# State space layer: products summed on GpSimd, transposed on TensorE, and scanned in one go

**Trace summary.** One profiled execution on the slowest core, in us unless ns is written; L12 is line 12 of the kernel. 1 busy time (PEld: TensorE's weight loads), 2 busy tenths in 40 slices (PEclk: granted clock), 3 DMA queues, 4 the chain that ended last, 5 costly groups with the idle time before them and its releaser, 6 DMA issues.

```text
span 3219.0 us, 52392 instructions
## 1 busy us (share of the span) xinstructions
PE 3145.1 (98%) x19570; PEld 2742.7 (85%) x19570; DVE 2044.2 (64%) x3811; ACT 1054.8 (33%) x2049; POOL 1417.5 (44%) x1185
## 2 busy tenths in 40 slices
PE   8999999989999999999999999999999999999998
PEld 8898989979998888878888888988889888888886
DVE  4757575755679312487777775555553777777766
ACT  3545454541123211232222221544341422222221
POOL 5434344423249233665555544411104755555533
PEclk9999999999999999999999999999999999999999
DMA  7211102052101211111111111000003011111111
GB/s 196 76 55 45 60 28 69 22 190 70 50 4 21 61 41 51 66 53 52 52 52 52 52 52 62 8 20 17 14 12 105 27 53 52 52 52 52 52 51 54
DMA packets 180105, 173.35 MB, mean 54 GB/s; under 512 B 50043, under 2 KB 162875, under 8 KB 179771
## 3 DMA queue, kind: packets, MB, share of 16 engines
q1 hardware_dynamic: 179838, 170.72, 16.8%
q10 hardware_dynamic: 96, 0.26, 0.0%
HBM read 156.97 MB, written 19.23 MB: 55 GB/s over the span
## 4 chain that ended last, share of the span: by engine, by line
PE 62%; DVE 2%; ACT 1%; issue 1%; POOL 1%; POOLq 0%; DVEq 0%; ACTq 0%
PE banks L2602 16%; PE banks L78 13%; PE banks L80 13%; PE banks L79 13%; PE banks L3419 2%; PE banks L3396 1%; PE banks L214 1%; PE banks L3353 0%; PE banks L3354 0%; POOL x L182 0%; PE banks L3335 0%; PE banks L3362 0%; POOL rstd L177 0%; ACT x L198 0%; PE banks L2229 0%
## 5 line engine op out<-in xcount | busy, mean ns | idle before, releaser
L2839 DVE TENSOR_TENSOR x<-x,banks 128x512 f32<-128x512 f32 x784 | 521.8, 687 | 240.2 <-PE banks L2602 230.3
L78 PE MATMUL banks<-winbuf_hi,xt_hi 128*128 128x256 f32 x1024 | 302.5, 295 | 12.2 <-ACT qkn L920 5.4
L80 PE MATMUL banks<-winbuf_hi,xt_lo 128*128 128x256 f32 x1024 | 290.4, 284 | 0.0
L79 PE MATMUL banks<-winbuf_lo,xt_hi 128*128 128x256 f32 x1024 | 290.3, 283 | 0.0
L78 PEld LDWEIGHTS banks<-winbuf_hi,xt_hi 128*128 128x128 f32 x1024 | 196.4, 192 | 33.3 <-issue 16.0
L78 PE MATMUL banks<-h1t_hi,f1w_buf_hi 128*128 128x512 f32 x512 | 199.5, 390 | 1.6 <-issue 1.6
L78 PE MATMUL banks<-h3t_hi,f2w_buf_hi 128*128 128x512 f32 x512 | 199.4, 390 | 1.6 <-issue 1.6
L80 PE MATMUL banks<-h1t_hi,f1w_buf_lo 128*128 128x512 f32 x512 | 199.2, 389 | 0.0
L80 PE MATMUL banks<-h3t_hi,f2w_buf_lo 128*128 128x512 f32 x512 | 199.2, 389 | 0.0
L79 PE MATMUL banks<-h3t_lo,f2w_buf_hi 128*128 128x512 f32 x512 | 199.2, 389 | 0.0
L79 PE MATMUL banks<-h1t_lo,f1w_buf_hi 128*128 128x512 f32 x512 | 199.2, 389 | 0.0
(11 more groups left out here) (544 smaller groups left out, 9433.1 us busy)
## 6 DMA issues: line engine op xcount, KB each, us to landing
f1w_raw<-in_w_ff SPq DMA_DIRECT2D x32, 1024.0 KB, 5.1
f2w_raw<-in_w_ff SPq DMA_DIRECT2D x32, 1024.0 KB, 5.0
winraw<-in_w_in SPq DMA_DIRECT2D x128, 128.0 KB, 3.3
gluw_raw<-in_ssm_w_glu SPq DMA_DIRECT2D x14, 512.0 KB, 4.4
x<-in_x SPq DMA_DIRECT2D x8, 512.0 KB, 6.5
wow_raw<-in_w_out SPq DMA_DIRECT2D x4, 1024.0 KB, 6.1
x<-in_x SPq DMA_DIRECT2D x1, 4096.0 KB, 15.8
gew_raw<-in_w_ple_gate SPq DMA_DIRECT2D x4, 1024.0 KB, 4.9
```

Source lines behind the costliest of these rows:

```text
L78: nc.tensor.matmul(out, a.hi, b.hi, start=start, stop=False)
L79: nc.tensor.matmul(out, a.hi, b.lo, start=False, stop=False)
L80: return nc.tensor.matmul(out, a.lo, b.hi, start=False, stop=stop)
L2839: nc.vector.tensor_tensor(xx, xx, chip.ps[:, 4 + 2 * (p % 2) + g, :], ALU.add).then_inc(s_acc, 1)
```

**Old kernel.**

| | us |
|---|---|
| median of 3 runs | 3222.91 (3220.38 to 3223.18) |
| profiled execution, its own time | 3220.77 |
| its span | 3219.0 |
| gated embedding, last sigmoid at | 933.81 |
| state space stage, first operation at | 936.06 |
| state space stage, last gelu at | 1075.85 |

**Reference program.**

```python
a_re = mag * jnp.cos(li * dt);  a_im = mag * jnp.sin(li * dt)
bb_re = coef_re[..., None] * br - coef_im[..., None] * bi     # and bb_im
bu_re = jnp.einsum('bsgc,gpc->bsgp', u, bb_re)                # and bu_im
_, _, h_re, h_im = lax.associative_scan(_complex_linear_combine, (a_re_t, a_im_t, bu_re, bu_im), axis=1)
y = (jnp.einsum('bsgp,gcp->bsgc', h_re, c_re) - jnp.einsum('bsgp,gcp->bsgc', h_im, c_im))
y = y + d_skip.reshape(N_GROUPS, SSM_GROUP) * u
y = jax.nn.gelu(y.reshape(bsz, seq, D_MODEL))
```

**Patch.**

- GpSimd forms the sum and the difference of the three input products, and `in_matrix` is eight transposes without a second accumulated term.
- The products of blocks 0 and 1, with the sums and differences of powers that they need, move into the gated embedding, behind GpSimd's weight splits. In the state space stage GpSimd's order becomes: output products of block b, then input products of block b + 2.
- TensorE adds the skip as one more matmul on each of the kernel's two banks; VectorE's addition goes, and the DMA waits for ScalarE's copy alone.
- The eight scans of a block become two, over 512 elements each; ScalarE fills a `decay` tile for them, with a zero at the start of each pair.
- At the start of the stage TensorE takes `in_matrix` of block 0 first.
- The area for DMA descriptors is set to 2,048 bytes, and the space up to the old start of the tiles, which does not move, holds the early products.

```diff
-BASE = 16640
+SCRATCH = 2048
+BASE = SCRATCH + 256 + 14 * 1024
@@ class S5
+    def in_factors(self, n, b):
+        rows = slice(b * S5_PB, (b + 1) * S5_PB)
+        left, right = (self.bsum, self.bb[0], self.bb[1])[n], (self.apr[0], self.ardif, self.apr[1])[n]
+        shape = [P, S5_PB, CL, GCH]
+        return left[:, rows, :].unsqueeze(2).to_broadcast(shape), right[:, rows, :].unsqueeze(3).to_broadcast(shape)
+
+    def early_products(self, pool):
+        tt = self.chip.nc.gpsimd.tensor_tensor
+        tt(self.ardif[:, :, :], self.apr[1][:, :, :], self.apr[0][:, :, :], ALU.subtract).then_inc(self.made, 1)
+        tt(self.bsum[:, :, :], self.bb[0][:, :, :], self.bb[1][:, :, :], ALU.add).then_inc(self.made, 1)
+        pool.wait_ge(self.made, 1)
+        tt(self.apr[1][:, :, :], self.apr[0][:, :, :], self.apr[1][:, :, :], ALU.add).then_inc(self.made, 1)
+        for e in range(2):
+            pool.wait_ge(self.made, 3 + 5 * e)
+            for n, dst in enumerate((self.first, self.early[e][1], self.early[e][0])):
+                tt(dst[:, :, :, :], *self.in_factors(n, e), ALU.mult).then_inc(self.made, 1)
+            pool.wait_ge(self.made, 3 + 5 * e + 3)
+            for dst, op in zip(self.early[e], (ALU.subtract, ALU.add)):
+                tt(dst[:, :, :, :], self.first[:, :, :, :], dst[:, :, :, :], op).then_inc(self.made, 1)
@@ stage_gated_embedding, gpsimd
             for n in range(1, chunks):
                 ws.do_split(pool, n)
+            t.early_products(pool)
@@ stage_s5, gpsimd
                 for n in range(3):
-                    nc.gpsimd.tensor_tensor(p[b % 2][n][:, :, :, :], bs[n], ar[n], ALU.mult).then_inc(s_p, 1)
+                    nc.gpsimd.tensor_tensor(p[b % 2][n][:, :, :, :], *t.in_factors(n, b), ALU.mult).then_inc(s_p, 1)
+                pool.wait_ge(s_p, made + 3)
+                for n, op in ((2, ALU.subtract), (1, ALU.add)):
+                    nc.gpsimd.tensor_tensor(p[b % 2][n][:, :, :, :], p[b % 2][0][:, :, :, :], p[b % 2][n][:, :, :, :],
+                                            op).then_inc(s_p, 1)
...
-            in_products(0)
             for b in range(NB):
-                if b + 1 < NB:
-                    in_products(b + 1)
                 out_products(b)
+                if b + 2 < NB:
+                    in_products(b + 2)
@@ tensor
                     for a in range(PB):
-                        out = chip.ps[:, 4 + c, a * P:(a + 1) * P]
-                        for n, by in ((0, chip.ident), ((2, minus), (1, chip.ident))[c]):
-                            last = nc.tensor.matmul(out, p[b % 2][n][:, a, :, :].rearrange("p j c -> p (j c)"),
-                                                    by[:, :], start=n == 0, stop=n != 0)
+                        last = nc.tensor.transpose(chip.ps[:, (4 if b else 0) + c, a * P:(a + 1) * P],
+                                                   src[c][:, a, :, :].rearrange("p j c -> p (j c)"), chip.ident[:, :])
...
+                for h in range(2):
+                    skip = diag[:, b * GB:(b + 1) * GB, :].rearrange("p (a h) c -> p h a c", h=2)[:, h]
+                    out = chip.ps[0:GCH, 2 + h, :].rearrange("p (a n) -> p a n", n=P)[:, :, 0:GCH]
+                    last = nc.tensor.matmul(out, chip.ident[0:GCH, 0:GCH], skip, start=False, stop=True,
+                                            skip_group_check=True)
...
+            in_matrix(0)
             tokens(0)
-            stay_awake(nc, chip, 0, 12)
-            in_matrix(0)
+            stay_awake(nc, chip, 7, 6)
+            chunk_states(0)
             tokens(1)
-            chunk_states(0)
             in_matrix(1)
+            stay_awake(nc, chip, 2, 6)
@@ scalar
+            def decays(b):
+                if b >= 2:
+                    act.wait_ge(s_sc, 2 * b - 2)
+                nc.scalar.activation(decay[b % 2][:, :, 1:NCHK], t.mag8[:, b * PB:(b + 1) * PB].unsqueeze(2).to_broadcast(
+                    [P, PB, NCHK - 1]), ACT.Copy).then_inc(s_dec, 1)
@@ vector
             def scanned(b):
+                dve.wait_ge(s_dec, b + 1)
...
-                    for a in range(PB):
-                        n = b * PB + a
-                        last = nc.vector.tensor_tensor_scan(ht[c][:, a, :], t.mag8[:, n:n + 1].to_broadcast([P, NCHK]),
-                                                            g[c][:, a, :], 0.0, ALU.mult, ALU.add)
-                    last.then_inc(s_sc, 1)
+                    nc.vector.tensor_tensor_scan(*(z[:, :, :].rearrange("p a n -> p (a n)") for z in (ht[c], decay[b % 2], g[c])),
+                                                 0.0, ALU.mult, ALU.add).then_inc(s_sc, 1)
...
             for b in range(NB):
                 turned(b)
-                with_skip(b)
                 scanned(b)
                 turned_back(b)
@@ kernel
-    nc = _bacc.Bacc("TRN2", target_bir_lowering=False, num_devices=1)
+    nc = _bacc.Bacc("TRN2", target_bir_lowering=False, num_devices=1, dynamic_dma_scratch_size=SCRATCH)
```

More of the change, by code:

```diff
@@ L1409, in embedding_stream @@
                                          (raw[:, KT:KT + KP, :], wp[:, :, n * CH:(n + 1) * CH])], per=2)
+S5_PB = 4
 class S5:
     def __init__(self, chip):
+        self.chip = chip
         at = chip.at
@@ L1430, in __init__ @@
         self.small = [at(f"brief{n}", 138 + 0.125 * n, [P, PAIRS]) for n in range(14)]
-        self.landed, = sems(chip.nc, None, "t5", "landed")
+        self.early = [[at(f"early{e}{c}", -12 + 4 * e + 2 * c, [P, S5_PB, CL, GCH]) for c in range(2)] for e in range(2)]
+        self.first = at("p_first", 102, [P, S5_PB, CL, GCH])
+        self.bsum = at("b_sum", -4, [P, PAIRS, GCH])
+        self.ardif = at("a_difference_back", -2, [P, PAIRS, CL])
+        self.landed, self.made = sems(chip.nc, None, "t5", "landed made")
+    def in_factors(self, n, b):
[16 more added lines that the diff above has]
+                tt(dst[:, :, :, :], self.first[:, :, :, :], dst[:, :, :, :], op).then_inc(self.made, 1)
     def load(self, sp, io):
@@ L1849, in stage_s5 @@
 def stage_s5(nc, chip, io, t, x, y, then):
-    NB, PB, GB = 8, 4, 8
+    NB, PB, GB = 8, S5_PB, 8
     n1 = CL + 1
     with ExitStack() as ctx:
-        (s_z, s_q, s_k, s_p, s_pt, s_ptc, s_kt, s_ke, s_ktc, s_tm, s_xb, s_ut, s_uc, s_s, s_h, s_hw, s_y, s_g, s_bb,
-         s_sc, s_sr, s_sum) = sems(nc, ctx, "s5", "z q k p pt ptc kt ke ktc tm xb ut uc s h hw y g bb sc sr sum")
+        (s_z, s_q, s_k, s_p, s_pt, s_ptc, s_kt, s_ke, s_dec, s_tm, s_xb, s_ut, s_uc, s_s, s_h, s_hw, s_y, s_g, s_bb,
+         s_sc, s_sr, s_sum) = sems(nc, ctx, "s5", "z q k p pt ptc kt ke dec tm xb ut uc s h hw y g bb sc sr sum")
         u = [chip.at(f"u{e}", 32 + 4 * e, [P, GB, NCHK]) for e in range(3)]
@@ L1864, in stage_s5 @@
         p = [[chip.at(f"p{e}{n}", 109.5 + 6 * e + 2 * n, [P, PB, CL, GCH]) for n in range(3)] for e in range(2)]
-        bsum, csum = (chip.at(name, kb, [P, PAIRS, GCH]) for name, kb in (("b_sum", 121.5), ("c_sum", 123.5)))
+        csum = chip.at("c_sum", 123.5, [P, PAIRS, GCH])
+        decay = [chip.at(f"decay{e}", kb, [P, PB, NCHK]) for e, kb in enumerate((-14, 121.5))]
         pw = [chip.at(f"pwtmp{n}", 125.5 + 2.25 * n, [P, PB, n1, GCH]) for n in range(3)]
         adif = chip.at("a_difference", 132.25, [P, PAIRS, n1])
-        ardif = chip.at("a_difference_back", 133.375, [P, PAIRS, CL])
         pt = [chip.at(f"pt{c}", 134.5 + 2 * c, [P, PB, P]) for c in range(2)]
@@ L1874, in stage_s5 @@
         bbs = [[chip.at(f"bbs{e}{c}", 158.5 + e / 2 + c / 4, [P, PB, GCH]) for c in range(2)] for e in range(2)]
-        minus = chip.at("minus_ident", 159.5, [P, P])
         block = ctx.enter_context(nc.Block())
@@ L1884, in _ @@
             for b in range(NB):
-                sp.wait_ge(s_ktc, b + 1)
+                sp.wait_ge(s_ke, b + 1)
                 if b >= 2:
@@ L1897, in in_products @@
             def in_products(b):
-                if b >= 2:
+                if b >= 4:
                     pool.wait_ge(s_pt, b - 1)
[L1900 to L1903, removed]
+                made = 5 * (b - 2)
                 for n in range(3):
-                    nc.gpsimd.tensor_tensor(p[b % 2][n][:, :, :, :], bs[n], ar[n], ALU.mult).then_inc(s_p, 1)
+                    nc.gpsimd.tensor_tensor(p[b % 2][n][:, :, :, :], *t.in_factors(n, b), ALU.mult).then_inc(s_p, 1)
[3 more added lines that the diff above has]
+                                            op).then_inc(s_p, 1)
             def out_products(b):
@@ L1910, in out_products @@
                 else:
-                    pool.wait_ge(s_sum, 6)
+                    pool.wait_ge(s_sum, 3)
                 cs = [pairs(z, b).unsqueeze(2).to_broadcast([P, PB, n1, GCH]) for z in (csum, t.c[0], t.c[1])]
@@ L1942, in in_matrix @@
             def in_matrix(b):
[L1944 to L1947, removed]
+                if b < 2:
+                    pe.wait_ge(t.made, 8 + 5 * b)
+                else:
+                    pe.wait_ge(s_p, 5 * (b - 1))
```

(41 more changed lines are left out.)

**Predicted.** In the state space stage the pace was to pass from TensorE to GpSimd, about 16 us a block. The stage's 5 to 6 us gain, less a 3 to 4 us embedding stall, gave about -2 us: 3220 us, between 3208 and 3231.

**Effect.** The edit hardly moved the run time (+0.18%).

The changed kernel takes 3227.51 us (median of 18 runs, 3223.41 to 3231.89) against 3222.24 us before (18 runs, 3220.06 to 3225.03): a ratio of 1.0018, 95% interval 1.0012 to 1.0025, about 5.3 us slower.

A forecast was written before the change was run, and what follows sets the result against it.

The forecast's parts named there:

- The mechanism: Gated embedding, 890 to 925 us: early products, about 13 us of GpSimd, land where VectorE is nearly full and already late.
- The price of the stall: Gated embedding: TensorE tolerates about 10 us of lag beside the early products and stalls for 3 to 4 us.
- the pace: State space stage: passes from TensorE, about 15.5 us a block, to GpSimd, 17.5 us or about 16 with overlap.
- the gain: State space stage: by the sum it loses about 5 to 6 us of its time.
- the tail: End of the state space stage, behind GpSimd, which ends about 7 us later: shrinks from 33 to about 21 us.
- The head start: Start of the state space stage: its first block starts some 9 us sooner.
- the case for slower: GpSimd and VectorE overlap nothing, 17.5 us a block, embedding stalls 5 us: about 3232 us; slower had chance 0.21.

**Why the prediction was wrong.**

The prediction was 3220 us, 2 us faster: it let the state space stage win 5 to 6 us and the gated embedding, the stage ahead of it, lose 3 to 4. Measured, the kernel was 5.3 us slower. In the traces the first is 2.8 and the second 7.7, and about 1.2 us more went behind both.

**Main cause.** The 13 GpSimd operations that were moved ahead into the gated embedding. The kernel before with nothing but these operations added (and the descriptor area that makes room for them) took 3230.2 us, 8.7 us more than the kernel before timed beside it (3221.5). In its trace the embedding lost 6.2 us, and the state space stage was as long as before (139.75 against 139.79 us). In the changed kernel with the same operations held back until VectorE had finished its rotation tables, the last sigmoid of the embedding was at 933.73 us, where it was before the change (933.81), and the kernel took 3224.2 us, 2.7 more than the kernel before beside it instead of 5.3. It did not win either, as the operations then held up the start of the state space stage by 4.1 us.

**The mechanism was right.** The prediction had VectorE late beside GpSimd, and TensorE waiting for VectorE. Ahead of that stage's end VectorE is full with operations that read two operands from SBUF, and GpSimd's operations keep them out: two rotation products took 3.37 us together, one alone takes 0.69. The Trainium skill, in "SBUF — State Buffer", section "SBUF: two separate sides", says that VectorE and GpSimd share a pair of ports as an exclusive lock, held for a whole instruction, which VectorE's operations with two SBUF inputs need against a GpSimd operation that reads SBUF. The traces agree: an addition of 0.4 us took 5.51 us beside one GpSimd split, while VectorE's operations with one operand in a bank kept their 0.41 us beside the early products. The holding up goes both ways: the moved operations took 17.9 us there, where about 13 were forecast.

**The price of the stall was mis-sized.** Of the two terms that failed this is the larger, and enough to turn the sign. The estimate was 3 to 4 us of waiting. TensorE waited 4.5 us (1.50 and 3.00), a little more. What the sum left out is the clock: after the 3.00 us of idling it was granted 0.50 (1.2 GHz) between 910 and 914 us, the matmuls stood 0.21 us apart instead of 0.12, and the next tile took about 6.5 us instead of 3.6. That is 2.9 us more, and with the waits 7.4 of the 7.7. How long the slow stretch lasts is not the same each time: with the early products in the kernel before, and in the changed kernel with the sums back on TensorE, it lasted 2.8 us behind the same wait, and the embedding lost 6.2 us.

**The state space stage: the pace was right, the gain was not.** The forecast that the pace would pass from TensorE to GpSimd, at about 16 us a block, was right: the scans of one block start 16.10 us after those of the block before, and TensorE, without a gap earlier, is busy for 69 of 79 us. With the sums of blocks 2 to 7 given back to TensorE it was busy for 79 of 79 us again, at 15.80 us a block, and the stage was 2.4 us shorter (134.6 against 137.0). GpSimd ended its products 113.0 us after the start of the stage instead of 107.3: 5.7 us later, where about 7 were forecast. The term that failed is the tail behind them. It was put at 21 us and took 25.1, from 1057.0 to the end of the last gelu at 1082.1 (before: 33.6). GpSimd's last products do not set it. TensorE had last waited for GpSimd at the last block but one (2.97 us), and from there on, at 1049.7 us, it worked to the end with one gap of 0.27 us, ahead of which it filled 2.5 us with matmuls that are thrown away (`stay_awake`), as it did before the change. On that way the clock cost 1.5 us: the matmuls that make the kernel inside a chunk (`kernels`) took 3.38 us there instead of 1.92. The other 2.6 us of the miss are the length of that way itself: with 1.92 us there the tail would have been 23.6.

**The head start was mostly given back.** VectorE took up the first block 5.5 us after the start of the stage instead of 16.6, so 11 us sooner where about 9 were forecast. But TensorE makes the kernel of block 1 ahead of the outputs of block 0, and it waited 6.33 us for GpSimd's products for that; VectorE, which had finished the scans of block 1, then waited 6.70 us for these outputs. The first gelu came only 4.7 us earlier in the stage (37.3 against 42.1 us after its start).

**The range** (3208 to 3231 us) held the result, but its lower part rested on the tail, and the case for slower on an embedding stall of 5 us and a pace of 17.5 us a block. The embedding lost more than that and the pace stayed at 16.1, so the result came into the range in another way than its bounds were made for, and in part by luck. Left open: the entry to the linear unit lost about 1.2 us at a clock of 0.79 in the changed kernel. In all six traces, those of the four variants included, TensorE stood still for 2.20 to 2.23 us there; behind it the matmuls were slow in three and at full speed in three, the kernel before among them. The cause was not tried.

**What to carry to other kernels.**

Before work is moved into an idle stretch of GpSimd, look at what VectorE does in that stretch: if it is full with two-operand work from SBUF, the stretch is not free. Behind VectorE's last such operation the work no longer held VectorE up, but here it then came so late that the next stage started 4.1 us later: count both. When a forecast makes a TensorE that was full wait, price the wait and, as the upper end of a range, the slow matmuls that can follow it, from rows at the lower clock. And when one engine's work is taken away, compare the next limits in numbers: here TensorE's 15.5 us a block gave way to 16.1 of GpSimd beside VectorE, so that the 2.7 us saved on `in_matrix` did not show in the pace at all.

**What the runs showed of the hardware that was not expected.**

- After some waits of 3 us TensorE ran at the lower clock, and after others not. In the changed kernel the next tile in the gated embedding took about 2.9 us more behind 3.00 us; in two other kernels with the same wait the slow stretch ended after 2.8 us. The `kernels` matmuls took 3.51 and 3.38 us behind waits of 2.98 and 2.97 us, and their usual 1.92 behind another of 2.97. What decides was not tried. A wait of 1.50 us in a full stretch was followed by a clock of 1.00 (3.70 of 3.70 us busy, 0.12 us apart).
- Eight short scans back to back took 2.6 us in one piece beside GpSimd before the change, with one GpSimd operation held up for all of it (3.58 us). In the changed order eight of the same scans took 10.7 us, with a GpSimd operation between every two. What decides between the two was not tried.
- Two long scans take 2.33 us alone and 4.0 to 4.2 beside GpSimd, the second starting 2.1 us after the first (992.52, 994.62). Of two instructions a GpSimd operation can hold up the second, of eight it held up seven: in this order of work fewer, longer instructions cost less.
